# Two modulation chunks in one bank: shared copy and turn for shift, key and gate rows

## What was changed

Chunks are paired: shift 0 with 1 and 2 with 3, the key chunks of a branch, and `gate1` with `gate2` of each head. The first of a pair writes its rows as before. The second uses a stationary operand whose view begins eight columns earlier, so that its rows land eight partitions further down in the same bank, added to what stands there. One copy and one turn, with the selecting matrix read as two column groups, then serve both chunks. Positions in the order of work, and the order of the loads in the head loop, are moved with it.

```diff
-    + [n for h in range(H) for n in (FILL[2 * h], ("gate1", h), FILL[2 * h + 1], ("gate2", h))] + FILL[2 * H:]
+    + [n for h in range(H) for n in (FILL[2 * h], ("gate1", h), ("gate2", h), FILL[2 * h + 1])] + FILL[2 * H:]
...
+RING = ([("scale", 0, 0), ("scale", 0, 1)] + [("scale", i) for i in range(1, 4)] + [("shift", i) for i in range(0, 4, 2)] + [("if",)]
+        + [("kv", KEYS[4 * i] // 2) for i in range(H // 2)] + [("kv", c) for c in VALUES[0] + VALUES[1][::-1]]
+        + [("gate1", h) for h in range(H)])
+SECOND = {("shift", 0): ("shift", 1), ("shift", 2): ("shift", 3), **{("kv", KEYS[4 * i] // 2): ("kv", KEYS[4 * i + 2] // 2) for i in range(H // 2)},
+          **{("gate1", h): ("gate2", h) for h in range(H)}}
+FIRST = {second: first for first, second in SECOND.items()}
+BESIDE = 8
...
+            def rows_beside(*name):
+
+                out = bank("row", *FIRST[name])
+                pe.wait_ge(*loaded(*name))
+                w = tiles2(slot_of(*name))
+                for k in range(KT):
+                    j, at = k % 4, k * C_ROWS - BESIDE
+                    if name[0] == "kv":
+                        few_rows = few_all[:, k * C_ROWS:(k + 1) * C_ROWS]
+                    elif k == 0:
+                        few_rows = c_0[:]
+                    else:
+                        few_rows = vec[:, V_C + at:V_C + at + C_ROWS]
+                    mm = pe.matmul(out[C_ROWS * j:C_ROWS * (j + 1), 0:2 * P], few_rows, w[:, :, k, :],
+                                   start=False, stop=(k >= 4), skip_group_check=True)
+                mm.then_inc(*T.step("rows", *name))
...
-                elif name[0] == "kv":
+                elif name in SECOND:
+                    n = N_SEL if name[0] == "kv" else 2
+                    both_sel = sel[:].rearrange("p (c n) -> p c n", c=2)[:, :, 0:n]
                     for t in range(2):
-                        mm = pe.matmul(out[:, 2 * P + t * N_SEL:2 * P + (t + 1) * N_SEL], b[:, t * P:(t + 1) * P], sel[:], start=True, stop=True)
+                        mm = pe.matmul(out[:, 2 * P + 2 * t * n:2 * P + 2 * (t + 1) * n], b[:, t * P:(t + 1) * P], both_sel, start=True, stop=True)
...
                     if j == 4:
                         if k == 2:
                             mod2_sum(0)
                         if k == 4:
                             rows("kv", KEYS[4] // 2)
-                        if k == 5:
+                    if j == 5:
+                        if k == 2:
+                            rows_beside("kv", KEYS[6] // 2)
+                        if k == 3:
                             turn_rows("kv", KEYS[4] // 2)
-                    if j == 5:
-                        if k == 4:
-                            rows("kv", KEYS[6] // 2)
-                        if k == 5:
-                            turn_rows("kv", KEYS[6] // 2)
...
                 rows("gate1", h)
                 diff_max_all(h)
+                rows_beside("gate2", h)
                 state_sum(h)
-                turn_rows("gate1", h)
...
+                turn_rows("gate1", h)
                 fill()
                 mlstm_values(h)
...
-                    rows("gate2", h)
                 else:
-                    rows("gate2", h)
                     exp_sums(h)
-                    turn_rows("gate2", h)
                     value_sums(h)
...
-            turn_rows("gate2", H - 1)
...
             key_rest(3)
+            row_copy("kv", KEYS[4] // 2)
             key_hi(6)
-            row_copy("kv", KEYS[6] // 2)
...
-                if h < H - 1:
-                    ada_cols("gate2", h)
```

More of the change, by code:

```diff
@@ L106 @@
 TURN = {name: sum(s == SLOT[name] for _, s in LOADS[:i + 1]) for i, (name, _) in enumerate(LOADS)}
-RING = ([("scale", 0, 0), ("scale", 0, 1)] + [("scale", i) for i in range(1, 4)] + [("shift", i) for i in range(4)] + [("if",)]
-        + [("kv", KEYS[2 * i] // 2) for i in range(H)] + [("kv", c) for c in VALUES[0] + VALUES[1][::-1]]
-        + [(part, h) for h in range(H) for part in ("gate1", "gate2")])
+RING = ([("scale", 0, 0), ("scale", 0, 1)] + [("scale", i) for i in range(1, 4)] + [("shift", i) for i in range(0, 4, 2)] + [("if",)]
[4 more added lines that the diff above has]
+FIRST = {second: first for first, second in SECOND.items()}
 N_SEL = DEC_T + 1
+BESIDE = 8
 class Steps:
@@ L188, in build @@
     p_t = nc.alloc_sbuf_tensor_at("p_t", [P, NPG + 1, P], F32, offset=ada_part_at + 4 * H * P)
-    sel_t = sb("sel_t", [P, 2, N_SEL])
-    sel = sb("sel", [P, N_SEL])
+    sel_t = sb("sel_t", [P, 2, 2 * BESIDE])
+    sel = sb("sel", [P, 2 * BESIDE])
+    c_0 = sb("c_0", [P, C_ROWS])
     sel_shift = sb("sel_shift", [P, P])
-    few = sb("few", [P, KT, C_ROWS])
+    few_all = sb("few", [P, BESIDE + KT * C_ROWS])
+    few = few_all[:, BESIDE:].rearrange("p (k c) -> p k c", c=C_ROWS)
     rs_few = sb("rs_few", [P, DEC_T + NKT])
@@ L589, in rows @@
             def rows(*name):
-                product("row", *name, banks=range(8) if name[0] in ("gate1", "gate2") else (6 + turn_of(name),))
+                product("row", *name, banks=range(8) if name[0] == "gate1" else (6 + turn_of(name),))
                 if reused("row", *name):
@@ L596, in rows @@
                     pe.wait_ge(*V.after("few"))
-                    few_rows = few
+                    few_rows = [few[:, k, :] for k in range(KT)]
                 else:
-                    few_rows = c_t
+                    few_rows = [c_t[:, k, :] for k in range(KT)]
                 if name == ("if",):
@@ L612, in rows @@
                     j = k % 4
-                    mm = pe.matmul(out[C_ROWS * j:C_ROWS * (j + 1), 0:width_of(name)], few_rows[:, k, :], w[:, :, k, :],
+                    mm = pe.matmul(out[C_ROWS * j:C_ROWS * (j + 1), 0:width_of(name)], few_rows[k], w[:, :, k, :],
                                    start=(k < 4), stop=(k >= 4), skip_group_check=True)
+                mm.then_inc(*T.step("rows", *name))
[13 more added lines that the diff above has]
+                                   start=False, stop=(k >= 4), skip_group_check=True)
                 mm.then_inc(*T.step("rows", *name))
@@ L625, in turn_rows @@
                 elif name == ("if",):
-                    mm = pe.matmul(out[0:P // 2, 2 * P:2 * P + N_SEL], b[:, 0:P // 2], sel[:], start=True, stop=True)
-                elif name[0] == "kv":
+                    mm = pe.matmul(out[0:P // 2, 2 * P:2 * P + N_SEL], b[:, 0:P // 2], sel[:, 0:N_SEL], start=True, stop=True)
+                elif name in SECOND:
+                    n = N_SEL if name[0] == "kv" else 2
+                    both_sel = sel[:].rearrange("p (c n) -> p c n", c=2)[:, :, 0:n]
                     for t in range(2):
-                        mm = pe.matmul(out[:, 2 * P + t * N_SEL:2 * P + (t + 1) * N_SEL], b[:, t * P:(t + 1) * P], sel[:], start=True, stop=True)
+                        mm = pe.matmul(out[:, 2 * P + 2 * t * n:2 * P + 2 * (t + 1) * n], b[:, t * P:(t + 1) * P], both_sel, start=True, stop=True)
                 else:
@@ L806, in _ @@
                             rows("shift", 0)
-                        if k == 3:
+                        if k == 4:
+                            rows_beside("shift", 1)
+                        if k == 5:
                             turn_rows("shift", 0)
-                        if k == 4:
-                            rows("shift", 1)
-                        if k == 5:
-                            turn_rows("shift", 1)
                         if k == 6:
                             rows("shift", 2)
-                        if k == 7:
-                            turn_rows("shift", 2)
                     if j == 3:
                         if k == 0:
-                            rows("shift", 3)
+                            rows_beside("shift", 3)
                         if k == 1:
-                            turn_rows("shift", 3)
+                            turn_rows("shift", 2)
                         if k == 4:
@@ L827, in _ @@
                         if k == 6:
+                            rows_beside("kv", 1)
+                        if k == 7:
                             turn_rows("kv", 0)
-                            rows("kv", 1)
-                        if k == 7:
-                            turn_rows("kv", 1)
                     if j == 4:
@@ L1329, in row_copy @@
                     act.wait_ge(*T.after("turn", *RING[n - 2]))
-                act.wait_ge(*T.after("rows", *name))
+                act.wait_ge(*T.after("rows", *SECOND.get(name, name)))
                 act.activation(row_buf[:, n % 2, 0:width_of(name)], bank("row", *name)[:, 0:width_of(name)], ACT.Copy).then_inc(*A.step("row_buf", *name))
@@ L1354, in key_few @@
                 j = KEYS.index(2 * c)
-                out = bank("row", "kv", c)[:, 2 * P:2 * P + 2 * N_SEL].rearrange("p (t n) -> p t n", t=2)
-                act.activation(kv_s[:, 2 * c:2 * c + 2, :], out[:, :, 0:DEC_T], ACT.Copy, scale=k_scale[j]).then_inc(*A.step("kv_s", c))
```

(43 more changed lines are left out.)

## What the kernel has to compute

```python
def adaln_terms(c, w_ada, b_ada):
    ada = jnp.einsum('bd,de->be', c, w_ada) + b_ada
    return jnp.split(ada[:, None, :], 6, axis=-1)

def layer_forward(x, c, p, ...):
    shift1, scale1, gate1, shift2, scale2, gate2 = adaln_terms(c, p['w_ada'], p['b_ada'])
    h = rms_norm(x, p['g_pre_mix']) * (1.0 + scale1) + shift1
    z = jnp.einsum('btd,de->bte', h, p['w_in'])
    mq, mk, mv, mo, mif, dq, dk, dv, gm, gd = split_columns(z)
    ...                       # mLSTM and differential attention, merged into y
    x = x + gate1 * rms_norm(y, p['g_post_mix'])
    h2 = rms_norm(x, p['g_pre_ffn']) * (1.0 + scale2) + shift2
    f, conv_new = conv_ffn(h2, p['w_up'], p['conv_w'], p['conv_b'], p['w_down'], conv0)
    x = x + gate2 * rms_norm(f, p['g_post_ffn'])
```

## The kernel as it stood

| | |
|---|---|
| time, median of 3 runs | 555.43 us (552.61 to 556.67) |
| profiled execution | 552.49 us, span 550.9 us |
| cores' spans | 544.3 to 550.9 us |
| granted TensorE clock, means of the cores | 0.978 to 0.994 |
| TensorE matmul busy | 522.2 us, 95% |
| VectorE / ScalarE busy | 267.0 us, 48% / 147.2 us, 27% |
| `row_buf` copies (L1331) | 26, 9.6 us busy |
| turns (L632) | 64 matmuls, median 251 ns |
| `ada` columns (L1664) | 32, 7.8 us busy |
| the chain that ended last | PE 79%, DMA 11%, DVE 4%, issue 3% |

### One profiled run, no edit

One profiled execution on the slowest core, in us unless ns is written; L12 is line 12 of the kernel. 1 busy time (PEld: TensorE's weight loads), 2 busy tenths in 40 slices (PEclk: granted clock), 3 DMA queues, 4 the chain that ended last, 5 costly groups with the idle time before them and its releaser, 6 DMA issues.

```text
span 550.9 us, 10278 instructions; the slowest of 8 cores (544.3 to 550.9 us)
## 1 busy us (share of the span) xinstructions
PE 522.2 (95%) x3744; PEld 450.9 (82%) x3744; DVE 267.0 (48%) x651; ACT 147.2 (27%) x343; POOL 28.3 (5%) x23
## 2 busy tenths in 40 slices
PE   4789999999999999999999999999898999999995
PEld 4567667777788678889988878889898999999995
DVE  1534366949765145562184757563404564333004
ACT  1435702432400030000643233238033511112001
POOL 0100255000000000002200000000000000000000
PEclk9899999999999999999899999999998999999999
DMA  7989284350320204324984446447863798888871
GB/s 144 206 238 259 115 208 161 121 209 1 153 68 11 77 1 177 130 76 162 328 277 154 154 158 228 149 158 242 287 223 129 277 294 284 293 292 280 284 258 40
DMA packets 17872, 100.62 MB, mean 183 GB/s; under 512 B 2824, under 2 KB 3228, under 8 KB 7840
## 3 DMA queue, kind: packets, MB, share of 16 engines
q1 hardware_dynamic: 17088, 97.84, 53.6%
q0 software_dynamic: 720, 2.12, 1.3%
q10 hardware_dynamic: 16, 0.02, 0.0%
HBM read 98.30 MB, written 1.67 MB: 181 GB/s over the span
## 4 chain that ended last, share of the span: by engine, by line
PE 79%; DMA 11%; DVE 4%; issue 3%; ACT 2%; DVEq 0%; SPq 0%; ACTq 0%
PE ps L586 25%; DMA w_raw<-weights 11%; PE ps L701 10%; PE ps L1288 7%; PE ps L739 6%; PE ps L740 5%; PE ps L741 5%; PE ps L613 3%; PE ps L1046 3%; PE ps L1234 2%; PE ps L1006 1%; PE ps L1200 1%; PE ps L980 1%; PE ps L644 1%; PE ps L632 1%
## 5 line engine op out<-in xcount | busy, mean ns | idle before, releaser
L586 PE MATMUL ps<-h,w_raw 128*128 128x134 f32 x576 | 66.4, 277 | 0.8 <-DVE a_ext L2150 0.8
L586 PEld LDWEIGHTS ps<-h,w_raw 128*128 128x128 f32 x576 | 66.1, 189 | 1.0 <-issue 1.0
L586 PE MATMUL ps<-ho,w_raw 128*128 128x134 f32 x448 | 56.0, 284 | 0.0
L586 PEld LDWEIGHTS ps<-ho,w_raw 128*128 128x128 f32 x448 | 54.1, 194 | 0.9 <-issue 0.6
L740 PE MATMUL ps<-w_raw_lo,x_hi 128*128 128x512 f32 x128 | 50.4, 393 | 0.0
L1681 DVE SCALAR_TENSOR_TENSOR ada_part<-w_raw,vec,ada_part 128x256 f32<-128x256 f32 x112 | 46.7, 489 | 0.0
L701 PE MATMUL ps<-x_hi,w_hi 128*128 128x512 f32 x128 | 44.0, 425 | 1.1 <-ACT x_hi L1339 0.9
L701 PE MATMUL ps<-x_lo,w_hi 128*128 128x512 f32 x128 | 40.0, 401 | 1.2 <-DVE x_lo L1701 1.2
L701 PE MATMUL ps<-x_hi,w_lo 128*128 128x512 f32 x128 | 40.6, 398 | 0.0
L1288 PE MATMUL ps<-g_ff,w_raw 128*128 128x134 f32 x352 | 40.4, 277 | 0.0
L1288 PEld LDWEIGHTS ps<-g_ff,w_raw 128*128 128x128 f32 x352 | 40.3, 190 | 0.0
(11 more groups left out here) (364 smaller groups left out, 790.6 us busy)
## 6 DMA issues: line engine op xcount, KB each, us to landing
w_raw<-weights SPq DMA_DIRECT2D x85, 1024.0 KB, 6.5
x<-x_prefix SPq DMA_DIRECT2D x8, 514.0 KB, 9.8
w_raw<-weights SPq DMA_DIRECT2D x4, 512.0 KB, 8.7
xo<-x_own SPq DMA_DIRECT2D x1, 536.0 KB, 6.8
y<-y SPq DMA_DIRECT2D x2, 268.0 KB, 2.2
state<-state_C POOLq DMA_DIRECT2D x1, 512.0 KB, 11.0
C_prompt<-C_out SPq DMA_DIRECT2D x1, 258.0 KB, 6.9
C_sample<-C_outs SPq DMA_DIRECT2D x1, 258.0 KB, 7.0
```

Source lines behind the costliest of these rows:

```text
L586: mm = pe.matmul(out, w[:, k, :], rhs[:, k, :], start=(k == 0), stop=(k == kt - 1), skip_group_check=True)
```

## On the chip

The edit saved 1.2% of the run time.

The changed kernel is faster: the ratio to the kernel before is 0.9877, with a 95% interval of 0.9842 to 0.9912, which is 6.8 us of 554.64; its profiled execution took 547.9 us against 552.49. A second measurement (the last experiment) gave 0.9914, interval 0.9890 to 0.9938. Executions in which the cores of one die ran at a lower granted clock are left out of both ratios; in the first four experiments every execution was like that, so of those only stretches ahead of the head norms are read, where the spans agree to 0.1 us with those of undisturbed executions.

The account below looks back on a forecast made before the run. TensorE, busy 95% of the span, was taken as the bound: turns 4 x 0.36 + 3 x 0.57 + 0.36 = 3.5 us, with waits of 0.9 and 0.6 together 5 us, less 0.5 to 1, giving 551.0 us, range 548.6 to 554.5.

Parts of the forecast that it names:

- The side: Whole kernel: faster by over 1% given 0.33, within 1% 0.62, slower by over 1% 0.05.
- TensorE bounds where the change acts, so time taken out there reaches the end: Key stage and head loop: TensorE runs product after product, others wait; most of the gain expected to reach the end.
- A turn in the key stage costs 0.36 us: Key stage: each of four removed shift and key turns held TensorE up 0.36 us to the next product's start.
- A gate turn with its wait costs 0.57 us, 0.36 in the last head, and the rows cover 0.6 us of waiting: Heads: removed turns save 3 x 0.57 + 0.36 us; second gate rows fill 0.6 us of waits for weighted keys.
- The third key chunk's 0.9 us wait goes, as its bank is another: Key stage: rows move to the bank mod2's first sums don't use, so their 0.9 us wait for VectorE should go.
- Half a microsecond to one is lost to VectorE's four columns and ScalarE's later copy: Four gate columns precede VectorE's sum of exponentials, and ScalarE's key copy precedes a key tile's split: 0.5 to 1 us lost.
- The way to a slower kernel, VectorE's sum late by 2 us in three heads: Heads: VectorE's late sum makes TensorE wait about 2 us in each of three, giving 557 us; slower by over 1%: 0.05.

Follow-up runs that it names:

- the last experiment: The changed kernel itself, unedited, timed again beside the one with gates apart: 548.54 us (4 executions), ratio 0.9914 to the kernel before.
- the first four experiments: Changed kernel with gates apart, with only gate sharing undone, or second query chunk in bank 6; kernel before with key banks swapped: heads 98.46, 96.83, other stretches 116.34, 51.84 us.

## Looking back

### Why the kernel became faster, and where the prediction failed

The main cause: eight turns, each a stop between long products on an engine that is busy 95% of the time, are gone from TensorE's line, and the gates' rows and turns stand at better places in each head. The four heads took 98.45 us before and 95.20 after. With the gates taken apart and put back to their old places they took 98.48 again; with the new places kept and only the sharing undone, 96.85. So 1.65 us of the heads' 3.25 is the sharing of four turns and 1.6 the places. The stretch behind the heads is another 0.6 us shorter. It held the last head's second gate turn. With the new places that turn stands among the heads and is one of the four in the 1.65, so the 0.6 counts with the places, 2.2 us in all; this last part is read from the program's order, and no run measured it alone. In the key stage four turns more are gone, and what no other edit explains there is 0.89 + 0.37 + 0.48 = 1.74 us; that it is the turns is read from the timeline, as no run undid the sharing there alone. A bank number made 1.0 us more, a new wait, less a gain of 0.16, took 0.4 back: 6.2 us in all on TensorE's line. The time of the whole program fell by 6.8 us (4.9 to 8.8) and, in a second measurement, by 4.8 (3.4 to 6.1).

The prediction was 551.0 us, a gain of 4.4 on the 555.43 that it started from; the changed kernel took 547.9, below the range, which began at 548.6. The side was right and the size too small. Of the 3.1 us between, 0.8 is the start (six executions of the kernel before have a median of 554.64), 1.8 are terms of the sum, and 0.6 is what the whole time fell by beyond TensorE's stretches. Step by step:

- **TensorE bounds where the change acts, so time taken out there reaches the end.** Right for the heads and the stretch behind them: with the gates alone taken apart, 552.13 and 553.16 us stood against 548.54 with them paired, 4.1 us, where the stretches say 3.25 + 0.6. Open for the key stage: that kernel with the gates apart took 1.0 us less than the kernel before, where its stretches say 2.3, and its two executions don't tell the one from the other.
- **A turn in the key stage costs 0.36 us.** Too small a size. The distance from the turn's start to the next product leaves out that this product is slow to get going: behind a turn the first group of two matmuls takes 0.55 us to the next start, without one 0.46. That makes 0.45 us. Two shift turns gave 0.89 and the key turns 0.37 and 0.48, 1.74 us where 1.44 were forecast. The lines below are the changed kernel on core 3: a place where the kernel before had a turn and now has none, and a turn that is left.

```profile
69.96 0.62 PE L727 MATMUL ps<-x_hi,w_hi 128*128 128x512 f32 x2
70.42 0.63 PE L727 MATMUL ps<-x_hi,w_lo 128*128 128x512 f32 x2
...
73.94 0.50 PE L655 MATMUL ps<-sel,row_buf 128*128 128x4 f32 x4
74.30 0.71 PE L727 MATMUL ps<-x_hi,w_hi 128*128 128x512 f32 x2
74.85 0.63 PE L727 MATMUL ps<-x_hi,w_lo 128*128 128x512 f32 x2
```

- **A gate turn with its wait costs 0.57 us, 0.36 in the last head, and the rows cover 0.6 us of waiting.** This is the step that failed most: 2.7 us were forecast and 3.9 found. The sharing itself was put too high, at 2.1 us for four turns: undoing it alone cost 1.65. The new places of rows and turns were put too low, at 0.6 us for the covered wait: they are worth 2.2. The 0.57 was taken as 1.17 us from the sum of exponentials to the values, less 0.60 for that sum. But 0.60 is a duration, which overlaps with what follows; from start to start the sum takes 0.44 us when nothing is behind it but the values, so 0.73 us went between these two starts. The rows' own surroundings were left out as well. In the kernel before (first fence, core 3) 2.48 us lie between the starts of the last small sum and of the values, in the changed one (second fence) 0.67; 1.31 us come back between the small transpose and the state's product, where 0.58 were. That is 2.48 - 0.67 - (1.31 - 0.58) = 1.08 us in this head. Part of it is the wait for VectorE's weighted keys, 0.20 us in the first fence, now covered by the rows.

```profile
277.20 0.38 PE L1030 MATMUL ps<-diag_t,ones 4*128 4x4 f32 x2
277.78 1.58 PE L980 MATMUL ps<-v_m,wk 128*128 128x129 f32 x12 [0.20 <-DVE wk L1907]
...
285.25 0.39 PE L933 MATMUL ps<-p_m_sum,ones 128*128 128x130 f32 x2
285.57 1.07 PE L613 MATMUL ps<-w_raw,vec 128*32 128x256 f32 x16
...
287.73 3.75 PE L1046 MATMUL ps<-s_t,v_d 128*128 128x260 f32 x16
```

```profile
278.09 0.38 PE L1049 MATMUL ps<-diag_t,ones 4*128 4x4 f32 x2
...
279.40 1.60 PE L999 MATMUL ps<-v_m,wk 128*128 128x129 f32 x12
...
286.95 0.39 PE L952 MATMUL ps<-p_m_sum,ones 128*128 128x130 f32 x2
287.18 0.60 PE L1056 MATMUL ps<-s_t_sum,ones 128*128 128x260 f32 x2
287.62 3.67 PE L1065 MATMUL ps<-s_t,v_d 128*128 128x260 f32 x16
```

- **The third key chunk's 0.9 us wait goes, as its bank is another.** Right, and shown alone: with nothing but the banks of the third and fourth key chunks' rows swapped in the kernel before, the stretch from the first modulation sum to the first value product went from 52.84 to 51.84 us.
- **Half a microsecond to one is lost to VectorE's four columns and ScalarE's later copy.** Wrong in its place, though the size, 0.6 against 0.4, was near. The sum of exponentials waited in one head only, by 0.15 us (0.37 from the start before it, where it is 0.22 in the first two heads); no key product waited for the later split. What was lost was elsewhere and not foreseen: the program numbers its products through the eight banks, and four products fewer moved the second query chunk from bank 3 to bank 7, which ScalarE was still to read, 0.54 us of waiting. With that chunk in bank 6, the stretch from the first value product to the transposes of the sample's keys fell from 116.95 to 116.36 us. The Trainium skill, page "PSUM — Partial Sum Buffer", section "PSUM bank collisions raise a hardware error", has semaphores guard such accesses by bank and quarter of the partitions, not by address. The kernel guards by whole bank; the two products here share partitions and first columns, so no run tells the rules apart.
- **The way to a slower kernel, VectorE's sum late by 2 us in three heads.** It did not happen; 0.15 us in one head is all there is of it.

Together: 5.0 us forecast on TensorE's line where 6.6 were found (gates 2.7 and 3.9, key stage 1.4 and 1.7, bank 0.9 and 1.0), and 0.6 taken off where 0.4 was lost. The range from 548.6 also allowed little for the chance of which core is slowest: two measurements of the same pair of kernels gave 6.8 and 4.8 us.

### What to carry to other kernels

On a full TensorE, cost a small product by the distance from the start ahead of it to a start well behind it, compared with a place where it is missing, and never by subtracting a duration from such a distance. When products that rotate through banks become fewer, list every product's bank and the one before in it, before and after: here one wait of 1.0 us went and one of 0.54 came by the numbering alone, and each could be had or avoided by one edit. Independent rows are well placed in a gap where TensorE waits anyway: here they covered 0.2 us in each of three heads.

### What the runs showed of the hardware

The clock moves by stretches of a few microseconds, and the same code meets it differently from core to core. Two stretches have two lengths, about 1.67 us apart, at equal work: from the first value product to the transposes of the sample's keys 116.5 or 118.2 us before and 116.95 or 118.6 after, and from the first up to the first down projection 85.4 or 83.7. Windows of core 0 of the changed kernel and of core 3 of the kernel before and after (us, busy us of the engines, then granted clock, DMA share, GB/s):

```profile
260.00:265.00 5.00, 5.00 (x26) 4.44 (x25) 0.49 (x2) 4.75 (x27) 3.72 (x4) 0.72 1.00 361
```

```profile
410.00:415.00 5.00, 4.58 (x25) 4.61 (x26) 4.89 (x21) 2.93 (x12) 0.00 (x0) 0.66 0.36 111
```

```profile
410.00:415.00 5.00, 5.00 (x45) 5.00 (x45) 2.02 (x10) 0.79 (x3) 0.00 (x0) 1.00 0.00 2
```

The granted clock of 0.72 and 0.66 is a mean of full and half speed (2.4 and 1.2 GHz): on core 3 before, the same ten matmul instructions of the up stretch take 2.26 us to the next start from 412.10 us and 1.16 from 415.63. In the first two windows 25 or 26 instructions are counted, 45 at full clock. Ahead of the first fence stand products of four rows and a wait of 0.54 us; but core 3 of the same kernel has both and a clock of 1.00 in that window, and core 0 of the kernel before fell to 0.80 there without the wait. Ahead of the second stand small outer products and a wait of 0.96 us, until the up projection begins at 410.42 us. Ahead of the third stand the same products and the same wait, the projection begins at 407.43 us, and the clock is full from there on. The shorter form of the up stretch was met by no core of the kernel before in its profiled execution, by four of the changed one's, by five in its second and by two of the kernel with the gates apart; whether the change has a part in that was not tried. The Trainium skill, page "TensorE: Matmul & The Clock Gate", says in "Part 1: The HAM clock gate" that the gate's watch runs freely, so that the same kernel has different numbers of slow matmuls at its start from run to run. The traces fit that further in as well, with 1.67 us on some cores and none on others. For a change of 1% it means that the slowest core's time is moved, by 1.67 us for each such step, without any edit, while the spans between fixed points of one engine's order repeat to about 0.1 us where no transfer and no clock step falls in.
